# Slot-rank one-hots moved to GpSimd, slot-weight products moved into the second expert of a mixture-of-experts kernel

### Which function is being tuned?

```python
g_sel = jnp.argmax(g_logits, axis=-1)                 # top-1 group of 4
top_v, top_i = lax.top_k(e_logits, TOP_K)             # top-2 of the 4 experts in it
wts = jax.nn.softmax(top_v, axis=-1) * p_g
eid = g_sel[:, None] * EXPERTS_PER_GROUP + top_i
...
dest = pad_starts[se] + jnp.arange(A) - starts[se]    # a token's slot: its rank in its expert
slot_tok = jnp.full((P,), T, jnp.int32).at[dest].set(st)
slot_w = jnp.zeros((P,), jnp.float32).at[dest].set(sw)
...
def expert_block(args):
    xi, e = args
    return (jax.nn.silu(xi @ w_gate[e]) * (xi @ w_up[e])) @ w_down[e]
...
y = jnp.zeros((T + 1, D), jnp.float32).at[slot_tok].add(yb.astype(jnp.float32) * slot_w[:, None])
```

### Which lines change?

- The one-hots of the slot ranks (r_hot) and the weights at the experts (ypick) are computed by GpSimd instead of VectorE, r_hot as ten operations of 128 columns instead of one of 1280. VectorE keeps the ranks themselves (slot_ranks) and signals them.
- So are the one-hots of the last two experts (hot), on GpSimd after its load of the fourth block.
- The ten slot-weight products, in TensorE's order so far between XT(1) and round 1, run in round 1: five after the second quarter, five after the third.
- VectorE copies their sum to sw in round 1 after the split of four parts, instead of ahead of round 1. TensorE's wait for this copy stays ahead of round 1's down products.
- rows_index moves from ahead of round 1 into round 1, overflow_counts from round 1 to round 2.
- The counts of the semaphore s_into are raised by one. In the branch for overflowing experts, VectorE first waits for it.

```diff
--- before.py
+++ after.py
@@ -783,6 +783,31 @@
                 after(pool, s_y, e - 1)
                 pool.tensor_copy(sw_now[:, e % 2:e % 2 + 1], sw[:, e:e + 1]).then_inc(s_swn, 1)
 
+            picked = onehot[:].rearrange("p k i e -> p (k i) e")
+            ranks, home, away, y_slot = (ybase[:, q] for q in range(4))
+
+            def slot_weights():
+
+                pool.wait_ge(s_sc[1], 64)
+                pool.wait_ge(s_into, 3)
+                for c in range(2 * NTILE):
+                    pool.tensor_scalar(r_hot[:, c], iota_s[:], ranks[:, c:c + 1], None, ALU.is_equal)
+                pool.tensor_tensor(ypick[:], picked, rep(rs[:, 14:16].rearrange("p k i -> p (k i)"), 2, NE), ALU.mult).then_inc(s_into, 1)
+
+            def last_one_hots(k):
+
+                if k == 0:
+                    pool.wait_ge(s_sc[0], 96)
+                    two = [ybase[:, 2 + q].rearrange("p (e i) -> p e i", e=2) for q in range(2)]
+                    pool.wait_ge(s_ovi, 1)
+                    step(pool.tensor_tensor(ybase[:, 1, 0:NTILE], slot_f[:, 0], slot_f[:, 1], ALU.subtract))
+                    step(pool.tensor_tensor(two[0], onehot[:, 0, :, LAST:NE].rearrange("p i e -> p e i"), rep(ybase[:, 1, 0:NTILE], 1, 2), ALU.mult))
+                    step(pool.tensor_tensor(two[1], two[0], rep(slot_f[:, 1], 1, 2), ALU.add))
+                    step(pool.tensor_tensor(two[0], two[1], rep(iota_r[:, LAST:NE], 2, NTILE), ALU.subtract))
+                for i in range(NTILE):
+                    last = pool.tensor_scalar(hot[:, k, i], iota_s[:], ybase[:, 2, NTILE * k + i:NTILE * k + i + 1], None, ALU.is_equal)
+                last.then_inc(s_into, 1)
+
             def add_rows(i, k, index, done, rows=y_rows):
                 n, col = TILES[i][1], k * NTILE + i
                 pool.indirect_dma_start(x2[0:n, i], None, rows, bass.IndirectOffsetOnAxis(index[0:n, col:col + 1], 0),
@@ -801,11 +826,15 @@
             pool.wait_ge(s_sc[1], 64)
             pool.wait_ge(s_xt, 1)
             block_in(1)
+            slot_weights()
             pool.dma_start(gfin[:], norm_final.unsqueeze(0).broadcast_to([P, D])).then_inc(s_gf, 16)
             for e in range(2, NE):
                 pool.wait_ge(s_xt, e if e > 2 else 2)
                 block_in(e)
                 slot_weight(e - 2)
+                if e == 3:
+                    last_one_hots(0)
+                    last_one_hots(1)
             slot_weight(NE - 2)
             pool.wait_ge(s_ovi, 1)
             pool.wait_ge(s_yst[0], 16 * LAST // 2)
@@ -1613,8 +1642,13 @@
             GU(part_of(0, 2), 0, 2, 6)
             GU(part_of(0, 3), 0, 3, 6)
             XT(1, 1, 16)
-            pe.wait_ge(s_into, 3)
-            slot_sums(ps[:, 7, 0:NE], [(r_hot[0:n, k * NTILE + i], ypick[0:n, k * NTILE + i]) for k in range(2) for i, (t0, n) in enumerate(TILES)])
+            slot_pairs = [(r_hot[0:n, k * NTILE + i], ypick[0:n, k * NTILE + i]) for k in range(2) for i, (t0, n) in enumerate(TILES)]
+
+            def slot_sum(k0, k1):
+                for k in range(k0, k1):
+                    last = pe.matmul(ps[:, 7, 0:NE], *slot_pairs[k], start=k == 0, stop=k == len(slot_pairs) - 1)
+                if k1 == len(slot_pairs):
+                    last.then_inc(s_rank, 1)
 
             def body(r, odd, last=False):
 
@@ -1624,9 +1658,14 @@
                 GU(part_of(r, 0, odd), odd, 0)
                 AT(r - 1, 1 - odd)
                 GU(part_of(r, 1, odd), odd, 1)
+                if isinstance(r, int) and r == 1:
+                    pe.wait_ge(s_into, 4)
+                    slot_sum(0, 5)
                 if not last:
                     XT(r + 1, 1 - odd, count(r + 1, 1 - odd))
                 GU(part_of(r, 2, odd), odd, 2)
+                if isinstance(r, int) and r == 1:
+                    slot_sum(5, 10)
                 GU(part_of(r, 3, odd), odd, 3)
                 after(pe, s_y, r - 1)
                 pe.wait_ge(s_hlo, r)
@@ -1679,7 +1718,7 @@
             Dn(part_of(r, 5, 1), 5)
             pe.wait_ge(s_hlo, NE)
             last_down(part_of(NE, 4), 4)
-            pe.wait_ge(s_into, 5)
+            pe.wait_ge(s_into, 6)
             transposes(P, [(ps[:, (3, 0)[k], P * i:P * i + P], hot[:, k, i]) for k in range(2) for i in range(NTILE - 1)], s_hot)
             transposes(TS, [(ps[:, 1, TS * k:TS * k + TS], hot[0:TS, k, NTILE - 1]) for k in range(2)], s_hot)
             last_down(part_of(NE, 5), 5)
@@ -1703,7 +1742,7 @@
                     with pe.If(n_ovf > i):
                         e = NE + i
                         pe.wait_ge(s_y, e + 1)
-                        pe.wait_ge(s_into, 5 + (2 * NTILE + 1) * (i + 1))
+                        pe.wait_ge(s_into, 6 + (2 * NTILE + 1) * (i + 1))
                         slot_sums(ps[:, 3, 0:1], [(r_hot_w[0:n, k * NTILE + j], ones[0:n, 0:1]) for k in range(2) for j, (t0, n) in enumerate(TILES)])
                         XT(e, 0, 16 * (NE // 2 + i + 1))
                         pe.wait_ge(s_xlo, e + 2)
@@ -2148,20 +2187,6 @@
                 part(9, dve.tensor_tensor(y_slot, away, y_slot, ALU.mult))
                 part(10, dve.tensor_copy(late_i[:], y_slot))
 
-            def slot_weights():
-
-                step(dve.tensor_tensor(ypick[:], picked, rep(iota_r[:], 1, 2 * NTILE), ALU.mult))
-                step(dve.tensor_reduce(home, ypick[:], AX_X, ALU.add))
-                step(dve.tensor_tensor(ranks, slot_f[:].rearrange("p k i -> p (k i)"), home, ALU.subtract))
-                dve.wait_ge(s_sc[1], 64)
-                step(dve.tensor_tensor(r_hot[:], rep(iota_s[:], 1, 2 * NTILE), rep(ranks, 2, CAP), ALU.is_equal))
-                dve.tensor_tensor(ypick[:], picked, rep(rs[:, 14:16].rearrange("p k i -> p (k i)"), 2, NE), ALU.mult).then_inc(s_into, 1)
-
-            def slot_weights_out():
-
-                dve.wait_ge(s_rank, NTILE + 2)
-                dve.tensor_copy(sw[:], ps[:, 7, 0:NE]).then_inc(s_slot, 1)
-
             def rows_index():
 
                 step(dve.tensor_scalar(home, home, float(CAP) / ROWS, None, ALU.mult))
@@ -2177,18 +2202,16 @@
                 step(dve.scalar_tensor_tensor(rows_i[:, 0:NTILE], low, float(EARLY), low, ALU.is_le, ALU.mult))
                 dve.scalar_tensor_tensor(rows_i[:, NTILE:], high, float(LATE), high, ALU.is_le, ALU.mult).then_inc(s_ovi, 1)
 
-            def last_one_hots(k):
-
-                if k == 0:
-                    dve.wait_ge(s_sc[0], 96)
-                    two = [ybase[:, 2 + q].rearrange("p (e i) -> p e i", e=2) for q in range(2)]
-                    dve.wait_ge(s_ovi, 1)
-                    step(dve.tensor_tensor(ybase[:, 1, 0:NTILE], slot_f[:, 0], slot_f[:, 1], ALU.subtract))
-                    step(dve.tensor_tensor(two[0], onehot[:, 0, :, LAST:NE].rearrange("p i e -> p e i"), rep(ybase[:, 1, 0:NTILE], 1, 2), ALU.mult))
-                    step(dve.tensor_tensor(two[1], two[0], rep(slot_f[:, 1], 1, 2), ALU.add))
-                    step(dve.tensor_tensor(two[0], two[1], rep(iota_r[:, LAST:NE], 2, NTILE), ALU.subtract))
-                dve.tensor_tensor(hot[:, k], rep(iota_s[:], 1, NTILE), rep(ybase[:, 2, NTILE * k:NTILE * k + NTILE], 2, CAP),
-                                  ALU.is_equal).then_inc(s_into, 1)
+            def slot_ranks():
+
+                step(dve.tensor_tensor(ypick[:], picked, rep(iota_r[:], 1, 2 * NTILE), ALU.mult))
+                step(dve.tensor_reduce(home, ypick[:], AX_X, ALU.add))
+                dve.tensor_tensor(ranks, slot_f[:].rearrange("p k i -> p (k i)"), home, ALU.subtract).then_inc(s_into, 1)
+
+            def slot_weights_out():
+
+                dve.wait_ge(s_rank, NTILE + 2)
+                dve.tensor_copy(sw[:], ps[:, 7, 0:NE]).then_inc(s_slot, 1)
 
             def y_kept(e, bank, banks):
                 slot, cols = e % 2, slice(512 * bank, 512 * (bank + banks))
@@ -2197,7 +2220,7 @@
                                          x_hi[:, slot].bitcast(F32).rearrange("p c t -> p (c t)")[:, cols], ALU.mult, ALU.subtract).then_inc(s_ylo, 1)
 
             def late_slot_weights(i):
-                first = 5 + i * (2 * NTILE + 1)
+                first = 6 + i * (2 * NTILE + 1)
                 dve.tensor_scalar(away, slot_f[:].rearrange("p k i -> p (k i)"), ovb[:, 1, i:i + 1], None, ALU.subtract).then_inc(s_into, 1)
                 dve.wait_ge(s_into, first + 1)
                 for k in range(2):
@@ -2238,11 +2261,13 @@
                 if not last:
                     x_out(r + 1, 1 - odd)
                 if isinstance(r, int) and r == 1:
+                    rows_index()
+                if isinstance(r, int) and r == 2:
                     overflow_counts()
                 part_lo(third_after(r, 2, odd))
-                if isinstance(r, int) and r in (1, 2):
-                    last_one_hots(r - 1)
                 part_lo(third_after(r, 3, odd))
+                if isinstance(r, int) and r == 1:
+                    slot_weights_out()
                 gated(r, odd)
```

(5 more changed lines are left out.)

### Where does the old version spend its time?

How to read it: one execution, slowest core, us unless ns; L and a number is a source line. 1 busy time by engine, 2 the same in 40 slices (tenths; PEclk the granted TensorE clock), 3 DMA queues, 4 the chain that set the end, 5 groups by cost and what they waited for, 6 DMA issues and landing times.

```text
span 1034.2 us, 17133 instructions
## 1 busy us (share of the span) xinstructions
PE 1006.6 (97%) x7036; PEld 895.5 (87%) x7036; DVE 661.7 (64%) x994; ACT 540.6 (52%) x719; POOL 181.9 (18%) x197
## 2 busy tenths in 40 slices
PE   9999999999999999999999999999999999999995
PEld 7999889998999888888988998878778888888884
DVE  5335842543223457767665666366898989889896
ACT  6237432522222345445475543233678878788874
POOL 1733000000000123332321020023111010010171
PEclk9999999999999999999999999999999999999998
DMA  8897546435446475475373280627999999999985
GB/s 200 226 224 165 72 68 96 79 39 102 82 42 142 87 125 64 78 71 61 102 224 124 62 270 21 244 82 258 415 411 414 412 414 414 413 415 412 416 184 140
DMA packets 118844, 203.47 MB, mean 197 GB/s; under 512 B 4749, under 2 KB 62125, under 8 KB 118770
## 3 DMA queue, kind: packets, MB, share of 16 engines
q1 hardware_dynamic: 103474, 149.04, 53.0%
q0 software_dynamic: 12656, 43.83, 12.9%
q10 hardware_dynamic: 2640, 9.57, 2.3%
HBM read 174.50 MB, written 27.93 MB: 196 GB/s over the span
## 4 chain that ended last, share of the span: by engine, by line
PE 82%; DVE 8%; ACT 5%; DMA 3%; issue 3%; POOL 0%; DVEq 0%; POOLq 0%; ACTq 0%; SPq 0%
PE ps L1265 22%; PE ps L1267 22%; PE ps L1266 21%; PE ps L1230 5%; PE ps L1425 2%; PE ps L1439 2%; DMA ring<-in_w_in_dram 1%; ACT w_hi L858 1%; PE ps L1401 1%; PE ps L1385 1%; PE ps L1333 1%; PE ps L1400 1%; PE ps L1540 1%; DMA xg<-x_rows 1%; DVE e_lo L1977 1%
## 5 line engine op out<-in xcount | busy, mean ns | idle before, releaser
L1977 DVE TENSOR_TENSOR e_lo<-raw,e_hi 128x2048 fp32r<-128x2048 f32 x96 | 219.1, 2287 | 27.2 <-ACT e_hi L1039 26.9
L1039 ACT ACTIVATE e_hi<-raw 128x2048 fp32r<-128x2048 f32 x96 | 184.0, 1918 | 54.0 <-PE ps L1267 43.4
L1265 PE MATMUL ps<-h_hi,w_hi 128*128 128x272 f32 x632 | 186.7, 295 | 0.0
L1267 PE MATMUL ps<-h_hi,w_lo 128*128 128x272 f32 x632 | 182.3, 288 | 0.0
L1266 PE MATMUL ps<-h_lo,w_hi 128*128 128x272 f32 x632 | 181.9, 288 | 0.0
L1765 DVE TENSOR_TENSOR w_lo<-ring,w_hi 128x2048 fp32r<-128x2048 f32 (+1 forms) x40 | 73.6, 1840 | 77.3 <-ACT w_hi L858 77.3
L858 ACT ACTIVATE w_hi<-ring 128x1024 fp32r<-128x1024 f32 (+1 forms) x56 | 79.6, 1422 | 78.3 <-PE ps L1267 72.6
L1265 PEld LDWEIGHTS ps<-h_hi,w_hi 128*128 128x128 f32 x632 | 119.1, 188 | 1.2 <-issue 0.7
L1266 PEld LDWEIGHTS ps<-h_lo,w_hi 128*128 128x128 f32 x632 | 119.1, 188 | 0.2
L1267 PEld LDWEIGHTS ps<-h_hi,w_lo 128*128 128x128 f32 x632 | 118.8, 188 | 0.0
L1265 PE MATMUL ps<-w_hi,h_hi 128*128 128x256 f32 x384 | 109.4, 285 | 0.0
(11 more groups left out here) (425 smaller groups left out, 2046.0 us busy)
## 6 DMA issues: line engine op xcount, KB each, us to landing
raw<-in_w_gate_dram SPq DMA_DIRECT2D x32, 1024.0 KB, 11.4
raw<-in_w_up_dram SPq DMA_DIRECT2D x32, 1024.0 KB, 10.0
raw<-in_w_down_dram SPq DMA_DIRECT2D x32, 1024.0 KB, 10.6
ring<-in_w_in_dram SPq DMA_DIRECT2D x24, 1024.0 KB, 10.3
x_rows<-zero POOLq DMA_DIRECT2D x16, 512.0 KB, 7.3
ring<-in_w_in_dram SPq DMA_DIRECT2D x16, 512.0 KB, 8.6
xg<-x_rows POOLq DMA_DIRECT2D x15, 512.0 KB, 6.2
y_rows<-yo ACTq DMA_DIRECT2D x14, 512.0 KB, 6.6
```

The source lines that it names most:

```text
L1039: act.activation(e_hi[buf][:], raw[slot][:], ACT.Copy).then_inc(s_ehi, 1)
L1265: pe.matmul(out, left[0], right[0], start=first, stop=False)
L1267: return pe.matmul(out, left[1], right[0], start=False, stop=final)
L1977: dve.tensor_tensor(e_lo[slot][:], raw[slot][:], e_hi[buf][:].bitcast(F32), ALU.subtract).then_inc(s_elo, 1)
```

### What were the times without the change?

| | |
|---|---|
| time, median of 3 runs | 1036.52 us (1034.99 to 1037.8) |
| time of the profiled execution | 1035.93 us |
| its span in the profile | 1034.2 us |
| TensorE busy | 1006.6 us (97%) |
| VectorE busy | 661.7 us (64%) |
| ScalarE busy | 540.6 us (52%) |
| GpSimd busy | 181.9 us (18%) |
| chain that ended last | PE 82%; DVE 8%; ACT 5%; DMA 3%; issue 3% |

### Did it help?

Change in run time: +1.1%.

The change made the kernel slower, by 1.1%: 1048.41 us, median of 6 runs (1047.15 to 1052.92), against 1037.97 us for 6 runs of the kernel before. The ratio is 1.0108, with a 95% interval of 1.0089 to 1.0128. The profiled execution took 1047.15 us, with a span of 1045.4 us (1034.2 before). Its first 723 us are about 1.0 us longer than before, ahead of everything that the change touches.

What follows compares the result with a forecast made beforehand. TensorE, without idle time from 760 us on, was taken to set the end, so delays to round 2's start are kept. +2.6 (products) + 4.8 (copy) - 1.3 (hh) = +6.1 us gave 1042.5 us, range 1038.8 to 1046.5.

Steps and rivals of the forecast that it cites:

- The hole: Ahead of round 1: products fill TensorE's wait for x_lo; moved, they leave it idle and cost 2.6 us inside the round.
- The copy: Ahead of round 1's down products: TensorE waits for e_hi, e_lo, then VectorE's copy out of bank 7, about 4.8 us.
- What comes back: At the start of round 2: its 1.33 us wait for VectorE's hh goes, counted as -1.3 us.
- the idle time was counted once: Sum over round 1 and the start of round 2: +2.6 + 4.8 - 1.3 = +6.1 us.
- The freed VectorE time: Ahead of round 1: VectorE's earlier freedom brings nothing, because the round still waits for the same x_lo.
- GpSimd's one-hots: Before round 1's products: ten take 4 to 6 us, ready near 736, wanted at 745; VectorE contention could add 1 or 2.

### Why was the prediction right in direction, and too small?

The change made the kernel slower, by 10.4 us in the medians (1037.97 to 1048.41 us, ratio 1.0108, interval 1.0089 to 1.0128). 1042.5 us had been forecast, 6.0 us more than the 1036.52 us then known for the kernel before, with a range up to 1046.5. Of the 5.9 us by which that time was missed, 1.5 us are the kernel before, whose median is 1037.97 us over six runs; 4.4 us are the change. The main cause is the place of VectorE's copy of the summed slot weights, behind the split of the next round's first weight part: it left TensorE idle for 4.52 us ahead of the down products, which then ran at half clock for a while. With the copy moved ahead of that split, and nothing else, the kernel took 1042.5 us, 5.9 less, and TensorE's idle time there was 0.99 us. The second cause is that the slot-weight products no longer fill a hole ahead of round 1 but lengthen the round. With the slot-rank one-hots, products and copy back ahead of round 1, the whole loss was gone: 1037.42 us, ratio 1.0000. With all one-hots back on VectorE, and products and copy left where the change put them, it stayed: 1048.17 us.

- **The hole.** The forecast said that the products had filled a wait for x_lo, so that TensorE would stay idle there and pay for them in the round. Right: 2.37 us idle ahead of round 1, and 1.33 + 1.52 = 2.85 us more inside it, for 2.6 forecast.
- **The copy.** The forecast said that the down products would wait for the e_hi of the part three on, then its e_lo, then the copy, 4.8 us. Right: e_hi at 758.17, e_lo at 760.12, copy at 762.33, 4.52 us of idle time.
- **What comes back.** 1.33 us that round 2 had waited for VectorE's hh, forecast and found.
- **The step that failed: the idle time was counted once.** The sum took every product after it at its old duration. The granted clock fell to 0.50, from 2.4 to 1.2 GHz, after each of the two idle spells. The first quarter took 5.22 us instead of 2.86, the down products 7.05 instead of 5.70: 3.7 us that no term held. With twenty unused transposes in the first hole the quarter took 2.88 us, and with the copy moved ahead the down products ran at full clock. In the run times the gain in the first quarter is shown only roughly: with all one-hots on VectorE and the copy moved ahead, the twenty transposes brought the median from 1042.68 to 1041.11 us. The Trainium skill, on the page TensorE: Matmul & The Clock Gate, section "What's actually happening", says that a gate passes a share of the clock's pulses by how busy the engine has been. The trace agrees: 1.00 while busy, 0.50 after the idle spells, 1.00 again after 4.9 us of slow work in the first quarter and 3.1 us in the down products.
- **Why the clock had not fallen before.** Before, TensorE waited 0.97 us for an e_lo in round 0 and 0.95 us for the block of round 1, and then worked without a break. After, VectorE is free earlier and the first of these waits is gone; TensorE reaches the block's wait earlier, idles 2.02 us, does 1.09 us of transposes and idles 2.37 us more. The freed VectorE time thus brought nothing, as forecast; it only moved idle time together. With the one-hots back on VectorE the waits were 0.96, 0.90 and 2.37 us, and the first quarter took 4.15 us instead of 5.22.
- **The step that was mis-sized: GpSimd's one-hots.** Ten operations had been put at 4 to 6 us, ready near 736 us. They took 9.61 us and, with the weights behind them, were ready at 740.8, since one takes 0.60 us by itself but up to 2.40 us while VectorE subtracts for an e_lo. The products, which wanted them at 748.6, did not wait. The load of the third block was issued 11 us late; its wait was 0.30 us in the profiled run, since the half clock had made TensorE late too. In the traced run with the twenty transposes in the first hole (1053.22 us, median 1051.09), the one-hots took 13.33 us, the wait was 5.16 us, and the gain was lost.
- **Two groups of run times.** The runs of the changed kernel lie at 1047 to 1049 us and, two of six, at 1052 to 1053. With the copy moved ahead there were again two groups 5 us apart, four runs of ten in the upper. With the one-hots on VectorE as well, none of ten was in it (1038.6 to 1044.5). Over all kernels, with the slot-rank one-hots on GpSimd 8 of 20 runs were in an upper group, above a gap of 3.0 us or more; with them on VectorE none of 34 lay above a gap wider than 2.2 us. So the upper group comes with GpSimd's slot-rank one-hots. That it is the late load is likely: the one trace from an upper group, that of the kernel with the filled hole, has the load issued 3.2 us later still and the wait of 5.16 us. No run of the changed kernel itself in that group was traced.

Together: 2.85 (products) + 4.52 (idle) + 2.36 + 1.35 (low clock) + 0.30 (late load) - 1.33 (hh) = 10.05 us, against 10.06 measured between the starts of rounds 1 and 2. The forecast's terms make 6.0 of it. The spans differ by 11.2 us. Of the other 1.1 us, 0.8 was there at the start of round 1, from 1.0 us that the kernel was already late at 723 us, ahead of all that the change touches; most of the rest goes with a wait of 0.41 us for an e_lo at the end of round 2, at 785.2 us, that the kernel before did not have.

### What carries over to other kernels?

An operation that another engine waits for must not stand in its queue behind one that needs that engine's latest result: here a copy of 0.17 us behind an unrelated split of 2.29 us cost 5.9 us. Before work is moved out of the critical engine's stream, look at what ended the wait next to it; work that fills a wait is free where it stands; here it was paid in full elsewhere. When a forecast leaves TensorE idle for some microseconds, add a term for the matmuls that follow at half clock, and ask which later wait the slow stretch hides.

### What did the runs show of the hardware?

- **Half clock after short idle spells.** Two waits of 2.02 and 2.37 us with 1.09 us of transposes between them took the granted clock to 0.50 for the next quarter. The one wait of 4.52 us did the same. Waits of 1.56 and 2.37 us did it too, in the kernel with all one-hots on VectorE and the copy moved ahead; with 0.90 and 2.37 us the quarter took 4.15 us, between 2.87 at full and 5.22 at half clock. The single waits of 0.95 and 1.33 us before the change did not, nor did 1.00 us ahead of the down products with the copy moved ahead. What one wait of 2 us alone would do, no run shows.
- **GpSimd held up by VectorE.** One GpSimd tensor_scalar of 128x128 fp32 took 597 ns at the least and 2395 ns at the most in the changed kernel, in which VectorE's subtractions of 2.29 us, with both inputs in SBUF, ran beside it: the two that took 2.39 us each started at 732.1 and 734.5 us, and two subtractions ran from 731.74 to 736.41; ten took 9.61 us there and 13.33 in the traced run with the filled hole. In the first, the last ended at 740.35 us, just ahead of the next subtraction at 740.71. In the second, the subtraction at 740.25 came before the end, and the last two took 3.29 us. VectorE's subtractions stayed at 2.29 us. The minimum, median and maximum in ns, for the changed kernel:

```profile
L794 POOL TENSOR_SCALAR r_hot<-iota_s,ybase x10: 597/601/2395, 730.7 to 739.7; 128x128 f32<-128x128 f32 x10
```

  The Trainium skill, on the page SBUF — State Buffer, section "Who interferes with whom", says that a VectorE instruction with both inputs in SBUF contends with a GpSimd instruction that reads SBUF, and that the order of issue decides which of the two is blocked. The trace agrees, in that the slow ones lie beside the subtractions and reach their length.
